# Eight pairs of an up projection by seven block products each, with weight sums kept in DRAM

## The chip, the cores and the metric

The kernel runs on one core of one Trainium2 chip. The metric is device time in microseconds (us), the median of three runs. Engines are named as in the profile: PE is TensorE (matmuls), PEld its weight loads, DVE VectorE, ACT ScalarE, POOL GpSimd, SP SyncE (it issues most DMAs). Each engine works its own queue in order; they meet through semaphores.

## What is computed

Two transformer-like blocks in sequence, in fp32, on 512 tokens (528 with 16 meta tokens in front) of width 1024. The change is in the feed-forward of the first block:

```python
h = h + rms_norm(mixed, norm_gains[layer, 1])
xn = rms_norm(h, norm_gains[layer, 2])
u = causal_depthwise_conv(xn @ w_up[layer], conv_w[layer], conv_b[layer])   # 1024 -> 2 x 2816, 3 taps
u_gate, u_val = jnp.split(u, 2, axis=-1)
ffn = (jax.nn.gelu(u_gate, approximate=True) * u_val) @ w_down[layer]       # 2816 -> 1024
h = h + rms_norm(ffn, norm_gains[layer, 3])
```

Ahead of it lie two attentions, their output projections with sigmoid gates, and `mixed = (...) @ w_out`. Behind it lies the second block, with a feed-forward of the same sizes, and adaptive modulation vectors from `silu(c) @ w_ada_2` (1024 -> 6144), which depend on nothing else and are computed on DVE bit by bit beside the first block.

## The kernel before

**Products in three parts.** Every fp32 product is made of three fp32r matmuls: each operand is split into a high part (a rounded copy, made by ACT) and a low part (the rest, made by DVE), and PE adds high x high, high x low and low x high (`three`, lines 601 to 603). Weights come in chunks of 1 MB (128 partitions x 2048 floats) in the order of `ORDER`, through two raw buffers: SP loads chunk n once chunk n - 2 is split (`weights`, L510 to L513), ACT copies it (L1608, once PE is done with chunk n - 2), DVE subtracts (L2332). `split_count(n)` is the value of the semaphores `w_hi` and `w_lo` at which chunk n is split.

**Order around the change.** After the attentions, fills 20 to 31 are left over of the gate projections (48 matmuls each) and output projections `y` (24 each): y 8, 9, gate 12, 13, y 10, 11, gate 14, 15, y 12 to 15. For a `y` DVE multiplies and adds (L2587, L2589), ACT makes the high part (L1848) and DVE the low part (L2592). At each even fill ACT and DVE split the next chunk; at fill 30 that is the first `wout` chunk. Then come four `wout` chunks of two tiles with 48 matmuls each, evacuated in turn by DVE (L2629) and ACT, then a norm, for which PE waits on DVE (L2640), and the up projection.

**Up projection.** 22 chunks, each a pair of a gate tile and a value tile of 128 columns; j = 0 to 43 numbers the tiles. A tile takes 8 row blocks x 3 products x 2 halves of 258 tokens. The input is not yet normalised: DVE's evacuation multiplies by the row norm (L2684), then does three taps of the convolution (L2689, L2692, L2695); ACT applies GELU (L1925), DVE multiplies gate and value (L2702). Four pairs of PSUM banks are in use in turn (`up_c` frees them). Once a pair DVE does one `ada` step of the modulation (L2568, from a 256 KB load into one of three buffers), and splits the next chunk but one. The down projection follows: 22 chunks of 0.5 MB in two groups of 11, PE 24 matmuls of 512 columns each; ACT and DVE narrow two rows of activations per turn (`narrow`, L1914 and L2665), and DVE does one or two `ada` steps.

**The second block's feed-forward** (`gu2`) already uses seven block products in 18 of its 22 pairs: (gate, value) x (two halves of the rows) x (two halves of the tokens) is a 2 x 2 x 2 product done with 7 multiplications of sums in place of 8. Its loop (L1557 to L1559 on PE) makes the four sums of weights on DVE (`sum_w`, L3110) in the same loop, the high and low parts of seven 512-column blocks (L2253 on ACT, L3122 on DVE), takes partial results out of PSUM on ACT (`keep`, L2285) and adds them on DVE (L3136, L3138). The blocks lie in a ring of eight places.

## Time and profile before

| | |
|---|---|
| median of three runs | 1527.98 us (1527.47 to 1529.26) |
| the profiled execution | 1527.86 us |
| its span, first to last instruction | 1526.1 us |
| mean granted PE clock | 0.995 |
| PE, DVE, ACT busy | 97%, 68%, 43% |
| fills 20 to 31 | about 358 to 406 us |
| `wout` | 406 to 453 us |
| up projection | 460 to 723 us |
| down projection | 723 to 849 us |
| block products of the second block | 1210 to 1389 us |
| DMA | 147.75 MB, mean 97 GB/s |

A row of the timeline gives start, duration, engine, line, operation, operands and count; in square brackets stands how long the engine sat idle before it and what ended that. A row of the waits gives total, times and the longest. A row of the stages gives for each engine the busy time and the instructions begun. Matmuls overlap, so their durations (0.28 us) say less than their distance.

### The profile page before, as it was taken

How to read it: one execution, taken by the hardware profiler on the slowest of the kernel's cores; microseconds unless marked ns; L12 is line 12 of the kernel's file. 1: busy time of each engine (PE TensorE's matmuls, PEld its weight loads, DVE VectorE, ACT ScalarE, POOL GpSimd, SP SyncE). 2: the span in 40 equal slices, each digit the busy share in tenths (PEclk: the TensorE clock that was granted, in tenths of full speed). 3: DMA queues.
4: the chain of work that ended last, by engine and by line, in shares of the span. 5: the costliest groups of instructions: out<-in, count | busy, mean ns of one | idle time of the engine just before them, and what ended most of it. 6: DMA issues, size and time to landing. Idle time of an engine off the chain costs nothing.

```text
span 1526.1 us, 27858 instructions
## 1 busy us (share of the span) xinstructions
PE 1478.5 (97%) x11729; PEld 1302.8 (85%) x11729; DVE 1037.5 (68%) x1481; ACT 654.6 (43%) x1052; POOL 23.8 (2%) x21
## 2 busy tenths in 40 slices
PE   9999999999999999999999899999989999999998
PEld 7988778889998999999788667768667999998876
DVE  5544458874547977777665776676778888885444
ACT  5343434343344222222343455546645555554353
POOL 0000000000000000000000020000000000000000
PEclk9999999999999999999999999999999999999999
DMA  5130124452322332232444212110113233322222
GB/s 187 57 135 29 43 74 137 158 164 79 125 84 77 114 129 105 104 132 77 147 152 157 70 60 101 56 36 28 43 42 111 84 111 112 111 98 83 86 94 83
DMA packets 37709, 147.75 MB, mean 97 GB/s; under 512 B 4177, under 2 KB 4433, under 8 KB 27857
## 3 DMA queue, kind: packets, MB, share of 16 engines
q1 hardware_dynamic: 36288, 142.76, 27.1%
q8 instruction: 93, 1.52, 0.4%
q10 hardware_dynamic: 1152, 2.16, 0.4%
q0 software_dynamic: 144, 1.05, 0.2%
q14 instruction: 32, 0.25, 0.1%
HBM read 143.86 MB, written 2.10 MB: 96 GB/s over the span
## 4 chain that ended last, share of the span: by engine, by line
PE 81%; DVE 10%; ACT 5%; issue 3%; DMA 1%; POOL 0%; ACTq 0%; DVEq 0%; SPq 0%
PE ps L601 18%; PE ps L602 18%; PE ps L603 18%; PE ps L1557 4%; PE ps L1558 4%; PE ps L1559 4%; DVE t L2332 2%; ACT t L1608 2%; PE ps L637 1%; PE ps L638 1%; PE ps L639 1%; PE ps L1263 1%; PE ps L1232 1%; PE ps L825 1%; DMA t<-in_XT 1%
## 5 line engine op out<-in xcount | busy, mean ns | idle before, releaser
L601 PE MATMUL ps<-t 128*128 128x258 f32 (+3 forms) x2144 | 683.4, 319 | 15.6 <-DVE t L2640 4.3
L602 PE MATMUL ps<-t 128*128 128x258 f32 (+3 forms) x2144 | 672.8, 314 | 0.0
L603 PE MATMUL ps<-t 128*128 128x258 f32 (+3 forms) x2144 | 672.6, 314 | 0.0
L601 PEld LDWEIGHTS ps<-t 128*128 128x128 f32 x2144 | 405.5, 189 | 60.1 <-issue 17.1
L603 PEld LDWEIGHTS ps<-t 128*128 128x128 f32 x2144 | 405.5, 189 | 26.1
L602 PEld LDWEIGHTS ps<-t 128*128 128x128 f32 x2144 | 405.2, 189 | 23.0
L2332 DVE TENSOR_TENSOR t<-t 128x1024 fp32r<-128x1024 f32 (+2 forms) x120 | 205.6, 1713 | 202.4 <-ACT t L1608 202.3
L1608 ACT ACTIVATE t<-t 128x1024 fp32r<-128x1024 f32 (+2 forms) x120 | 173.8, 1448 | 186.0 <-PE ps L603 171.7
L1557 PE MATMUL ps<-t 128*128 128x256 f32 x504 | 141.8, 281 | 0.1
L1559 PE MATMUL ps<-t 128*128 128x256 f32 x504 | 141.8, 281 | 0.0
L1558 PE MATMUL ps<-t 128*128 128x256 f32 x504 | 141.8, 281 | 0.0
L1557 PEld LDWEIGHTS ps<-t 128*128 128x128 f32 x504 | 95.1, 189 | 0.3 <-issue 0.3
L1558 PEld LDWEIGHTS ps<-t 128*128 128x128 f32 x504 | 95.1, 189 | 0.0
L1559 PEld LDWEIGHTS ps<-t 128*128 128x128 f32 x504 | 95.1, 189 | 0.0
L3122 DVE TENSOR_TENSOR t<-t 128x1024 fp32r<-128x1024 f32 (+1 forms) x79 | 78.8, 1004 | 20.3 <-ACT t L2253 20.3
L1925 ACT ACTIVATE t<-t 128x512 f32<-128x512 f32 x22 | 13.9, 632 | 152.8 <-DVE t L2695 152.8
L2253 ACT ACTIVATE t<-t 128x1024 fp32r<-128x1024 f32 (+1 forms) x79 | 68.9, 882 | 6.2 <-PE ps L603 3.7
L2568 DVE SCALAR_TENSOR_TENSOR t<-t 128x512 f32<-128x512 f32 x84 | 62.8, 748 | 3.9 <-DMA t<-in_W 1.0
L2684 DVE TENSOR_TENSOR t<-ps,t 128x516 f32<-128x516 f32 x44 | 30.5, 692 | 44.2 <-PE ps L603 41.2
L2665 DVE TENSOR_TENSOR t<-t 128x512 fp32r<-128x512 f32 x88 | 56.6, 685 | 1.2 <-ACT t L1914 1.2
L1914 ACT ACTIVATE t<-t 128x512 fp32r<-128x512 f32 x88 | 50.1, 616 | 3.2 <-DVE t L2702 3.2
L3110 DVE TENSOR_TENSOR t<-t 128x512 f32<-128x512 f32 x72 | 49.6, 688 | 1.3
(332 smaller groups left out, 1744.7 us busy)
## 6 DMA issues: line engine op xcount, KB each, us to landing
t<-in_W SPq DMA_DIRECT2D x74, 1024.0 KB, 4.8
t<-in_W SPq DMA_DIRECT2D x62, 512.0 KB, 3.3
t<-in_W SPq DMA_DIRECT2D x100, 256.0 KB, 3.6
t<-in_W SPq DMA_DIRECT2D x4, 644.0 KB, 3.7
t<-in_XT ACTq DMA_DIRECT2D x8, 264.0 KB, 8.4
out<-t SPq DMA_DIRECT2D x8, 256.0 KB, 2.7
t<-in_W SPq DMA_DIRECT2D x1, 1056.0 KB, 4.9
t<-in_ROPE POOLq DMA_DIRECT2D x1, 1024.0 KB, 5.2
```

The source lines that it names most:

```text
L601: pe.matmul(out, wh, xh, start=first, stop=False)
L602: pe.matmul(out, wh, xl, start=False, stop=False)
L603: return pe.matmul(out, wl, xh, start=False, stop=last)
L1557: pe.matmul(out, wh, xh[:, k, :], start=(k == 0 and b in (0, 1)), stop=False, skip_group_check=True)
L1558: pe.matmul(out, wh, xl[:, k, :], start=False, stop=False, skip_group_check=True)
L1559: ins = pe.matmul(out, wl, xh[:, k, :], start=False, stop=(k == 3), skip_group_check=True)
L1608: ac.activation(placed(whi_w, n), block_of(wraw_w, n), ACT.Copy).then_inc(S["w_hi"], 1)
L2253: ins = ac.activation(wfh[:, at:at + 512 * len(r)], src[:, a:a + 512 * len(r)], ACT.Copy)
L2332: dv.tensor_tensor(placed(wlo_w, n), block_of(wraw_w, n), placed(whi_w, n).bitcast(F), ALU.subtract).then_inc(S["w_lo"], 1)
L2568: dv.scalar_tensor_tensor(out=x, in0=raw(n)[:, :], scalar=condc[:, k:k + 1], in1=x, op0=ALU.mult, op1=ALU.add).then_inc(S["a_acc"], 1)
L2665: dv.tensor_tensor(al[v % 4][:, :], src[:, v % 22, :], ah[v % 4][:, :].bitcast(F), ALU.subtract).then_inc(S["an_lo"], 1)
L3122: ins = dv.tensor_tensor(wfl[:, at:at + w_], src[:, a:a + w_], wfh[:, at:at + w_].bitcast(F), ALU.subtract)
```

## The change

The first 14 pairs of the up projection stay as they are ("plain"). The last eight are made of seven block products of 12 matmuls each (`up_product`), so 84 matmuls for 96, and their operands are these:

- Activations: DVE makes the normalised input `zu` (`z_tile`), ACT and DVE its high and low parts and those of four sums (`b_high`, `b_low`, `turn_sum`, `turn_high`, `turn_low`), in the shadow of the plain pairs; two of the four sums are split only after the last plain tile, since they lie where `x2h`, `x2l` were.
- Weights: the four sums of blocks of each pair are made on DVE in place, well ahead: SP loads a chunk (`sums_load`), DVE does four operations (`up_sums`, the first seven units after the fills given in `SUM_FILLS`, the eighth at the second `wout` tile), SP stores it to a DRAM tensor (`sums_store`). Later SP loads the seven blocks of a pair from the weights and from that tensor into a ring of eight places (`up_load`), ACT and DVE make high and low parts (`up_high`, `up_low`).
- Results: ACT takes partial results out of PSUM (`up_keep`), DVE adds them (`up_gather`). The evacuation no longer multiplies by the norm in these pairs.

In all pairs the first tap moves from DVE to ACT (`first_tap`), and DVE's other taps come one tile later. The 22 `ada` steps of the up projection move to the down projection (`ADA_DOWN`, now up to three a turn: 28 in the first group of 11, 20 in the second), with their column sums on PE. SP issues the `rope` load in place of GpSimd. Buffers are placed anew.

```diff
+PLAIN_UP = 14
+FAST_UP = 22 - PLAIN_UP
...
+    return (7 * f + b + 4 * (UP0 % 2)) % 8
+def up_runs(f, bs):
...
+            def sums_store(i):
+                sp_.wait_ge(S["gu_x"], 4 * i + 4)
+                if i >= FOX_SUMS + 2:
+                    sp_.wait_ge(S[f"d_h{2 + i % 2}"], sums_landed(i - 2))
+                sp_.dma_start(SUMS[i], sums_buf(i)[:, :, :].rearrange("p a n -> p (a n)")).then_inc(S[f"d_h{2 + i % 2}"], 16)
...
+            def up_load(f, part):
+                at, width = W_AT["up", PLAIN_UP + f]
+                raw_ = W[128 * at:128 * (at + width)].rearrange("(p n) -> p n", p=128)
+                for bs in up_loads(f, part):
+                    for b in bs:
+                        i = 7 * f + b
+                        sp_.wait_ge(S["w_lo"], split_count(UP0 - 2) if i < 4 else split_count(UP0 - 1) if i < 8 else up_split(i - 8))
+                    o, p = 512 * up_place(f, bs[0]), 512 * (1, 2, 0, 1, 2, 0, 3)[bs[0]]
+                    src_ = raw_ if bs[0] in (0, 1, 5) else SUMS[f]
+                    sp_.dma_start(wrf[:, o:o + 512 * len(bs)], src_[:, p:p + 512 * len(bs)]
+                                  ).then_inc(S[f"d_h{2 * part + f % 2}"], 16)
 
...
+                    sums_load(1)
+                for i in {26: (0, 1), 27: (2,), 28: (3,), 29: (4, 5), 30: (6,), 31: (7,)}.get(n, ()):
+                    sums_store(i)
+                    if i + 2 < FAST_UP:
+                        sums_load(i + 2)
+            for i in range(PLAIN_UP - 2):
                 weights(AT["up", i] + 2)
-                for a in ADA_UP[i]:
-                    ada(a)
+            for i in (FAST_UP - 2, FAST_UP - 1):
+                sp_.wait_ge(S[f"d_h{2 + i % 2}"], sums_landed(i))
+            for f in range(FAST_UP):
+                for part in range(4):
+                    up_load(f, part)
+            for i in range(2):
+                weights(AT["down", i])
             for c in range(22):
                 weights(AT["down", c] + 2)
                 for a in ADA_DOWN[c]:
                     ada(a)
...
                     pe.wait_ge(S["pow"], 3)
                     spread_aside(TQ).then_inc(S["spr"], 1)
...
+            def up_product(f, b):
+                out = bank(4 * ((f + PLAIN_UP) % 2) + (3, 0, 1, 3, 1, 2, 3)[b], 258)
+                xh, xl, c = up_ops[b]
+                pe.wait_ge(S["w_lo"], up_split(7 * f + b))
+                if b == 0:
+                    pe.wait_ge(S["up_c"], 2 * PLAIN_UP + 2 * f - 2)
+                if b in (3, 4, 6):
+                    pe.wait_ge(S["keep"], 4 * f + {3: 1, 4: 2, 6: 3}[b])
+                if f == 0:
+                    pe.wait_ge(S["m_lo"], (12, 16, 17, 18, 16, 19, 20)[b])
+                at = 512 * up_place(f, b)
+                first = b in (0, 1, 2, 5)
+                for k in range(4):
+                    wh, wl = (x[:, at + 128 * k:at + 128 * k + 128] for x in (wfh, wfl))
+                    pe.matmul(out, wh, xh[:, k, c], start=(first and k == 0), stop=False, skip_group_check=True)
+                    pe.matmul(out, wh, xl[:, k, c], start=False, stop=False, skip_group_check=True)
+                    ins = pe.matmul(out, wl, xh[:, k, c], start=False, stop=(k == 3), skip_group_check=True)
+                ins.then_inc(S["mm_up"], 1)
+            for f in range(FAST_UP):
+                for b in range(7):
+                    up_product(f, b)
...
+            def first_tap(j):
+                i, part = j // 2, j % 2
+                col = i + 22 * part
+                if i >= 1:
+                    ac.wait_ge(S["up_a"], i)
+                ac.wait_ge(S["up_c"], j + 1)
+                ac.activation(uu[part][:, :], uc[part][:, 4:TQ], ACT.Identity, bias=V("cb", col), scale=V("cw", 3 * col + 2)
+                              ).then_inc(S["up_t"], 1)
...
+                gelu(i)
+            up_high(0, 2)
+            turn_high(2)
+                i, more = PLAIN_UP + f, f + 1 < FAST_UP
+                if f >= 1:
+                    up_keep(f - 1, 3)
+                    gelu(i - 1)
+                    first_tap(2 * i - 1)
+                up_keep(f, 0)
+                if more:
+                    up_high(f + 1, 0)
+                else:
                     narrow(0, 0, dh1, aF, "up_a")
                     narrow(0, 1, dh1, aF, "up_a")
-                if i == 1:
-                    split(AT["up", 3])
-                ac.wait_ge(S["up_u"], 6 * i + 3)
-                ac.activation(uu[0][:, :], uu[0][:, :], ACT.Gelu_apprx_tanh).then_inc(S["up_gl"], 1)
+                up_keep(f, 1)
+                if more:
+                    up_high(f + 1, 1)
+                up_keep(f, 2)
+                if more:
+                    up_high(f + 1, 2)
+                else:
+                    split(AT["down", 0])
+                first_tap(2 * i)
+                if more:
+                    up_high(f + 1, 3)
...
+            def up_sums(i, ops=(0, 1, 2, 3)):
+                a22, a11, a12, a21 = (sums_buf(i)[:, z, :] for z in range(4))
+                for o in ops:
+                    if o == 0:
+                        dv.wait_ge(S[f"d_h{i % 2}"], sums_landed(i))
+                    else:
+                        dv.wait_ge(S["gu_x"], 4 * i + o)
+                    out, x, y, op = ((a22, a21, a22, ALU.add), (a21, a11, a21, ALU.subtract), (a11, a22, a11, ALU.subtract),
+                                     (a12, a12, a11, ALU.subtract))[o]
+                    dv.tensor_tensor(out, x, y, op).then_inc(S["gu_x"], 1)
...
                 fill_b(f)
+                if f in SUM_FILLS:
+                    up_sums(SUM_FILLS[f])
...
                 split(AT["wout", c] + 1)
                 for i in range(2):
                     j = 2 * c + i
+                    if j == 1:
...
+            def up_low(f, part):
+                dv.wait_ge(S["w_hi"], up_split(7 * f + up_blocks(part)[0]))
+                for r in up_runs(f, up_blocks(part)):
+                    at = slice(512 * up_place(f, r[0]), 512 * up_place(f, r[0]) + 512 * len(r))
+                    ins = dv.tensor_tensor(wfl[:, at], wrf[:, at], wfh[:, at].bitcast(F), ALU.subtract)
+                ins.then_inc(S["w_lo"], 1)
...
+            def up_gather(f, part):
+                b = 4 * ((f + PLAIN_UP) % 2) + 2 * part
+                dv.wait_ge(S["up_u"], 2 * (2 * PLAIN_UP + 2 * f + part) - 2)
+                dv.wait_ge(S["keep"], 4 * f + 3 + part)
+                dv.wait_ge(S["mm_up"], 2 * PLAIN_UP + 7 * f + (5, 7)[part])
+                dv.tensor_tensor(halves(uc[part][:, :]), halves(up_k[part]), pair(b, 258), ALU.add).then_inc(S["up_c"], 1)
...
+            for j in range(2 * PLAIN_UP):
                 i, part = j // 2, j % 2
-                u, c, col = uu[part], uc[part], i + 22 * part
...
+                if j >= 2:
+                    dv.wait_ge(S["up_u"], 2 * j - 2)
+                dv.wait_ge(S["mm_up"], j + 1)
+                dv.tensor_tensor(halves(uc[part][:, :]), pair(2 * (j % 4), TQ // 2), halves(rst[:, 0:TQ]), ALU.mult
+                                 ).then_inc(S["up_c"], 1)
+                if 4 <= j < 12:
+                    z_tile(j - 4)
+                if j >= 1:
+                    taps(j - 1)
+                if j >= 2 and part == 0:
+                    gated(i - 1)
+                if 5 <= j < 13:
+                    b_low(j - 5)
+                if j in (13, 14):
+                    turn_sum(2 * j - 26)
+                    turn_sum(2 * j - 25)
+                if j in (15, 16):
+                    turn_low(j - 15)
+                if j == 2 * PLAIN_UP - 1:
+                    up_low(0, 0)
+                    up_low(0, 1)
+            for f in range(FAST_UP):
+                i, more = PLAIN_UP + f, f + 1 < FAST_UP
+                if f >= 1:
+                    up_gather(f - 1, 1)
+                    up_low(f, 3)
+                taps(2 * i - 1)
+                gated(i - 1)
+                if f == 0:
+                    up_low(0, 2)
+                    turn_low(2)
+                    up_low(0, 3)
+                    turn_low(3)
+                if more:
+                    up_low(f + 1, 0)
+                    up_low(f + 1, 1)
+                else:
...
-                if j >= 2:
-                    dv.wait_ge(S["up_u"], 3 * j - 3)
-                dv.wait_ge(S["mm_up"], j + 1)
...
-                dv.wait_ge(S["up_c"], j + 1)
-                dv.tensor_scalar(u[:, :], c[:, 4:TQ], V("cw", 3 * col + 2), V("cb", col), ALU.mult, ALU.add
-                                 ).then_inc(S["up_u"], 1)
...
-                if part == 1:
-                    for a in ADA_UP[i]:
-                        ada(a)
-                    dv.wait_ge(S["up_u"], 3 * j + 3)
-                    dv.wait_ge(S["up_gl"], i + 1)
-                    dv.tensor_tensor(aF[:, i, :], uu[0][:, :], u[:, :], ALU.mult).then_inc(S["up_a"], 1)
+                up_gather(f, 0)
+                if more:
+                    up_low(f + 1, 2)
+                else:
+                    split(AT["down", 0])
+                taps(2 * i)
+            up_gather(FAST_UP - 1, 1)
+            taps(43)
+            gated(21)
```

## Rows read from the trace of the kernel before

**Rows 1.** The page: busy time by engine, and the chain that ended last.
```profile
PE 1478.5 (97%) x11729; PEld 1302.8 (85%) x11729; DVE 1037.5 (68%) x1481; ACT 654.6 (43%) x1052; POOL 23.8 (2%) x21
PE 81%; DVE 10%; ACT 5%; issue 3%; DMA 1%; POOL 0%; ACTq 0%; DVEq 0%; SPq 0%
```

**Rows 2.** Stages: span, PE, PEld, DVE, ACT, POOL, granted clock, DMA share, GB/s.
```profile
500.00:720.00 220.00, 220.00 (x1884) 219.70 (x1883) 173.84 (x222) 48.82 (x41) 0.00 (x0) 1.00 0.31 111
1210.00:1389.00 179.00, 178.91 (x1512) 178.73 (x1511) 151.40 (x200) 101.14 (x169) 0.00 (x0) 1.00 0.30 104
```

**Rows 3.** Timeline of DVE, one pair of the up projection and the next.
```profile
699.75 0.69 DVE L2684 TENSOR_TENSOR t<-ps,t 128x516 f32<-128x516 f32 x1 [2.33 <-PE ps L603]
...
701.13 0.75 DVE L2692 SCALAR_TENSOR_TENSOR t<-t 128x512 f32<-128x512 f32 x1
701.92 0.75 DVE L2695 SCALAR_TENSOR_TENSOR t<-t 128x512 f32<-128x512 f32 x1
702.59 0.74 DVE L2568 SCALAR_TENSOR_TENSOR t<-t 128x512 f32<-128x512 f32 x1
...
711.31 0.70 DVE L2684 TENSOR_TENSOR t<-ps,t 128x516 f32<-128x516 f32 x1 [2.34 <-PE ps L603]
```

**Rows 4.** Timeline of DVE, a block-product pair of the second block.
```profile
1304.44 1.41 DVE L3110 TENSOR_TENSOR t<-t 128x512 f32<-128x512 f32 x2
...
1307.55 0.68 DVE L3122 TENSOR_TENSOR t<-t 128x512 fp32r<-128x512 f32 x1
1309.45 1.22 DVE L3122 TENSOR_TENSOR t<-t 128x1024 fp32r<-128x1024 f32 x1 [1.22 <-ACT t L2253]
```

**Rows 5.** Timeline of DVE, fills 24 to 30.
```profile
379.66 2.29 DVE L2332 TENSOR_TENSOR t<-t 128x2048 fp32r<-128x2048 f32 x1 [8.04 <-ACT t L1608]
...
387.75 1.23 DVE L2332 TENSOR_TENSOR t<-t 128x1024 fp32r<-128x1024 f32 x1 [0.18 <-ACT t L1608]
396.02 1.23 DVE L2332 TENSOR_TENSOR t<-t 128x1024 fp32r<-128x1024 f32 x1 [7.05 <-ACT t L1608]
397.33 0.69 DVE L2587 TENSOR_TENSOR t<-t,ps 128x516 f32<-128x516 f32 x1
...
402.40 0.70 DVE L2592 TENSOR_TENSOR t<-t 128x516 fp32r<-128x516 f32 x1 [0.77 <-ACT t L1848]
404.14 2.29 DVE L2332 TENSOR_TENSOR t<-t 128x2048 fp32r<-128x2048 f32 x1 [1.04 <-ACT t L1608]
```

**Rows 6.** Timeline of PE: the start of `wout`, the start of up.
```profile
406.48 0.38 PE L601 MATMUL ps<-t 128*128 128x258 f32 x1 [0.62 <-DVE t L2332]
...
460.38 0.55 PE L601 MATMUL ps<-t 128*128 128x258 f32 x1 [3.85 <-DVE t L2640]
...
464.17 0.39 PE L603 MATMUL ps<-t 128*128 128x258 f32 x1
464.38 0.29 PE L601 MATMUL ps<-t 128*128 128x258 f32 x1
```

**Rows 7.** The page: DMA issues, with KB each and us to landing.
```profile
t<-in_W SPq DMA_DIRECT2D x74, 1024.0 KB, 4.8
```

**Rows 8.** Timeline of ACT, a block-product pair of the second block.
```profile
1307.67 0.63 ACT L2300 ACTIVATE t<-t 128x512 f32<-128x512 f32 x1 [1.30 <-DVE t L3136]
1308.36 1.06 ACT L2253 ACTIVATE t<-t 128x1024 fp32r<-128x1024 f32 x1
1309.72 0.39 ACT L2285 ACTIVATE t<-ps 128x256 f32<-128x256 f32 x1 [0.30 <-PE ps L1559]
```

**Rows 9.** DMA rate over the first 30 us, in slices of 0.75 us.
```profile
GB/s 0 0 99 252 372 260 340 408 401 377 391 419 445 428 431 391 384 402 383 306 6 0 131 44 393 426 393 33 0 0 98 229 404 448 219 0 0 0 0 0
```

**Rows 10.** Timeline of DVE, the splits of two turns of the down projection.
```profile
775.74 1.23 DVE L2332 TENSOR_TENSOR t<-t 128x1024 fp32r<-128x1024 f32 x1 [2.77 <-ACT t L1608]
...
781.36 1.23 DVE L2332 TENSOR_TENSOR t<-t 128x1024 fp32r<-128x1024 f32 x1 [2.53 <-ACT t L1608]
```

**Rows 11.** Waits of PE between 700 and 860 us: total, times, longest.
```profile
PE ps L601 <- DVE t L2665: 0.6, 1, 0.6
```

310 lines of the change are left out of this document (224 added, 86 removed).

## Prediction

> **What bounds the kernel now.** I read the busy shares first [rows 1]: TensorE (PE) is busy 97% of the span and carries 81% of the chain that ended last, VectorE (DVE) only 68% and 10%. Then the two stages that matter: the up projection runs with PE busy for all of 220 us, and the second block's feed-forward, which already works by seven block products, for 178.91 of 179 us [rows 2]. In both, a microsecond less of PE is a microsecond less of span, as long as DVE (79% and 85% busy there) keeps ahead. So I count matmuls, and then walk DVE's and ScalarE's (ACT's) queues through each place that the change adds to.
>
> **PE's saving.** A pair of up tiles is 2 x 2 x 8 x 3 = 96 matmuls of 258 columns. DVE takes up the second tile of one pair at 699.75 and of the next at 711.31 [rows 3], so a pair costs 11.56 us, or 0.1204 us a matmul. A pair by seven block products is 7 x 4 x 3 = 84 such matmuls, 10.11 us. Eight pairs save 8 x 12 x 0.1204 = 11.56 us. That block products run at this pace is shown by the second block: 1512 matmuls of 256 columns in 179 us, 0.1184 us each [rows 2].
>
> The Trainium skill (TensorE: Matmul & The Clock Gate, "Wait — 56ns, not 53.3ns?") gives a warm matmul N ÷ 2.4 GHz and about 2.5 ns more; estimated from it, 258 columns are 110 ns and the saving 10.6 us. The rows show 120.4 ns, so I stay with 11.56.
>
> **The sums of weights, beside the output projections.** Added are eight units, each a 1 MB load, four DVE operations over 128x512, each waiting for the one before, and a 1 MB store. Two such operations in a row take 1.41 us in the second block [rows 4], so a unit is 2.85 us of DVE. Where has DVE room?
> - Units 0 and 1 follow fills 22 and 23. DVE is idle for 8.04 us before 379.66 [rows 5]; 5.7 us fit. Nothing.
> - Units 2 and 3 follow fills 25 and 26, in the idle 7.05 us before 396.02 [rows 5]. The split between them moves from 387.75 to 390.4 and ends at 391.6; the projection that reads it starts after 394. Nothing.
> - Units 4 and 5 follow fills 28 and 29, and here DVE has hardly any room: the two fills take it from 397.33 to 403.1, it waits 1.04 us, and splits the first `wout` chunk from 404.14 [rows 5]. PE waits for that split already and starts 0.62 us late, at 406.48 [rows 6]. With two units between: fill 28 to 400.15, unit 4 to 403.0, fill 29 to 405.85, unit 5 to 408.7, the split (2.2 us) to 410.9. PE starts `wout` at 411.0 in place of 406.5: **4.5 us lost**; only the 1.04 us of idle time covered anything.
> - Unit 6 follows fill 31, unit 7 the first evacuation of `wout`: fills 30 and 31 end near 416.5, unit 6 at 419.4, the next split at 421.6, and PE, started at 411.0 with 96 matmuls, asks for it at 422.5. Covered by 0.9 us.
>
> SyncE (SP) issues the stores and loads in order with the weight loads: a store waits for its sums, and the weight load behind it waits too. 1 MB lands 4.8 us after issue [rows 7], and each of these chunks is issued at least 7 us before ACT reads it, so that costs nothing unless the traffic backs up (rival below).
>
> **The way into the block products.** The low parts of the first two blocks (`up_low(0, 0)`) are coded at j = 27, behind DVE's wait for the last plain tile, that tile's evacuation, and the two taps of tile 26. From the tile's end at 0: evacuation 0.65 until the next may start, taps 0.79 + 0.67 [rows 3], a subtraction over 128x1024 1.22 [rows 4], in all 3.3, and 0.1 for the start: **3.4 us in which PE has nothing that it may do**. In the kernel before, the next pair's weights are split ahead of time. I walked the first block pair too: its operands come at 4.5, 7.3, 8.4, 9.6 and 10.8, each before PE, at 3.4 + 1.44 per block, asks; the tightest is ACT's second `up_keep`, at 8.5 against 9.2, which hangs on a load that can only be issued at 3.4. I put 0.2 on that.
>
> **PE's clock.** Both waits may cost more than their length. After the wait of 3.85 us before 460.38, matmuls follow each other at half the level: 18 of them take until 464.38, 4.0 us in place of 2.2, and only then is the spacing 0.12 again [rows 6]; 1.8 us lost. The bounds are 0 and some 2.5 for the wait of 5.1 us (4.5, and 0.6 that is there before), 0 and 1.8 for the one of 3.4. The nearest row is this one, so I take 1.7 for the first and, as the second is shorter and has dense work on both sides, 1.0: **2.7 us**.
>
> **In the block pairs.** DVE per pair: 3584 columns of low parts, 3 x 1.22 + 0.68 [rows 4]; two gathers 1.4, four taps 3.0, the product 0.7: 9.4 us of 10.11. The first taps go to ACT, the `ada` step goes to the down projection. ACT: high parts 3 x 1.06 + 0.63, four keeps of 0.39, GELU and two first taps at 0.63 [rows 8]: 7.3 us. I walked both queues through one pair: DVE waits 0.3 us for the fifth block and is done 0.3 us before the next gather may start; PE finds each operand at least 1 us early. Taken at nothing. If a wait for ACT comes on top, as the 1.22 us that DVE has once a pair in the second block [rows 4], a pair takes up to 10.6: at most 0.4 to 0.5 x 8, some 3.5 us. Loads rise to 7 x 256 KB in 10.1 us, 182 GB/s, against over 400 in the busiest slices [rows 9].
>
> **Edits at nothing.** In a plain pair DVE loses a first tap per tile and an `ada` step of 0.74, and gains at most 3 us of normalised and turned tiles, where it waits 2.34 us a pair now [rows 3]. In the down projection there are up to three `ada` steps a turn, at 0.8: with 2.35 for split and narrowing 4.8 of the 5.62 us cadence, where DVE waits 2.5 us now [rows 10]; were that cover gone, each 0.1 us a turn would cost 2 us over 22 turns. PE's column sums stay twelve. The rope load moves from GpSimd's queue to SP behind the same waits; behind it on SP are loads that wait for later splits anyway. At the end of up the narrowing has no `ada` step ahead of it, and the 0.6 us wait there [rows 11] may shrink by 0.2.
>
> **Sum:** -11.56 + 4.5 + 3.4 + 2.7 + 0.2 - 0.2 = **-1.0 us**. The profiled execution took 1527.86 us (span 1526.1 and 1.8 around it), 0.1 below the median of 1527.98. The median becomes 1527.0.
>
> **Rivals.**
> - *The waits are not there, or the clock is free* (20%). If DVE is through units 4 and 5 before PE asks, -11.56 + 3.4 + 1.0 = -7.2, 1520.8; if only the clock stays up, -11.56 + 4.5 + 3.4 = -3.7, 1524.3; with nothing lost, 1516.4. For it: all waits of PE here are short, and the clock is the one price that I can't count. Against: the orders of the queues are fixed in the code, and DVE has 1 us of idle time between 397.3 and 406.4.
> - *The traffic of the sums backs up* (18%), slower. From 390.4 (unit 2's sums done) to 405.85, where DVE needs unit 5's data, the queue must move store 2, load 4, the first `wout` chunk, store 3 and load 5: 5.24 MB in 15.4 us, 340 GB/s. Loads at the kernel's start ran at some 380 GB/s over 12 us [rows 9], which makes 13.8 us and 1.2 for the first bytes: just in time. The point from which it decides is that 340 GB/s. If stores run at half the pace (no row shows a large one), it is 3.15/0.38 + 2.1/0.19 + 1.2 = 20.5 us, 5 us late: 1532.
> - The skill (DMA: Bandwidth & Descriptors, "Where 436 GB/s comes from") holds one core's HBM traffic to about 358 GB/s; estimated from it the 5.24 MB take 14.6 us, late by some 0.4. Its chance is within this rival's.
> - *DVE bounds the block pairs* (7%): up to 3.5 us more, 1530.5. Against it: in the second block DVE is busy for 151.40 of 179 us, and PE misses 0.1 us [rows 2].
> - *The sums are not where the diff says, or the edit leaves 96 matmuls a pair* (2%): 1528.
>
> **How the numbers follow.** Forecast case 53%: 1527.0, its own range 1524 to 1530 (the clock's bounds of 0 to 4.3 for 2.7, and 1 us of bookkeeping). The range for 8 in 10 reaches down to the first rival's 1520.8 and up to the backed-up traffic: 1520.5 to 1532.5. A measurement here can tell about 0.2%, 3 us, from no change. Faster by more: the 20%, and the low end of the forecast, 0.28. Slower by more: the traffic, and some of the DVE case and of the forecast's top end, 0.20. Within: 0.52.
>
> **What would show it.** 96 matmuls fewer and block pairs every 10.1 us: the saving. One wait of PE of about 5 us before `wout`, near 406 to 411, for DVE's split behind two units of sums; if it is under 1 us, my order of DVE's queue is wrong. A wait of 3.4 us where the plain pairs end, released by the low parts of block 0. A half clock after either. No wait of DVE for data ahead of unit 5. The prediction is wrong if the plain pairs or the down projection show waits of PE that they did not have, or block pairs come at over 10.2 us.

## The result, and the profile after

| | before | after | ratio, 95% interval |
|---|---|---|---|
| median of 20 runs each | 1528.09 us | 1530.76 us | 1.0013, 1.0007 to 1.0019 |
| lowest to highest | 1527.47 to 1529.66 | 1527.35 to 1532.19 | |
| the profiled execution, its span | 1527.86, 1526.1 | 1532.19, 1530.3 | |

The changed kernel is 2.7 us slower, where a gain of 1.0 us was forecast: a change of sign, small but clear of its interval. That is within the 0.2% named ahead as "the same", and inside the range. The profiled execution is the slowest of the 20, so the account below, made on its trace, explains 4.3 us and not the 2.7 of the medians; which term is smaller in the median run is not known. Its mean granted clock, 0.990, is also the median of the 20 (0.986 to 0.992), beside 0.995 for the kernel before.

The page of the changed kernel, busy time and the chain that ended last, against [rows 1]:

```profile
PE 1470.8 (96%) x11633; PEld 1293.8 (85%) x11633; DVE 1069.8 (70%) x1520; ACT 719.6 (47%) x1167; POOL 23.0 (2%) x20
...
PE 77%; DVE 11%; ACT 5%; issue 3%; DMA 2%; POOL 0%; ACTq 0%; DVEq 0%; SPq 0%
```

The 96 matmuls are gone, and PE is busy 7.7 us less (1478.5 to 1470.8). Not 11.6: a matmul at half clock counts as busy twice as long. PE's share of the span fell from 97% to 96% and its share of the chain from 81% to 77%, so the saving was filled with waiting and with slower matmuls. Where, the timeline of PE says. The rows are the first operation behind each wait that the change touches (start, duration, operation, in brackets the idle time before it and its releaser):

```profile
412.66 0.58 PE L725 MATMUL ps<-t 128*128 128x258 f32 x1 [6.50 <-DVE t L2564]
...
468.94 0.55 PE L725 MATMUL ps<-t 128*128 128x258 f32 x1 [3.85 <-DVE t L2892]
...
640.83 0.58 PE L1236 MATMUL ps<-t 128*128 128x258 f32 x1 [3.44 <-DVE t L2970]
...
730.94 0.48 PE L725 MATMUL ps<-t 128*128 128x512 f32 x1 [0.69 <-DVE t L2917]
794.97 0.47 PE L725 MATMUL ps<-t 128*128 128x512 f32 x1 [0.39 <-DVE t L2917]
...
863.50 0.47 PE L725 MATMUL ps<-t 128*128 128x512 f32 x1 [0.93 <-DVE t L3067]
```

The wait before `wout` was 0.62 us, at 406.48 [rows 6], and is 6.50. The way into the block products has its 3.44 us. The wait of 3.85 us at the start of up is as before. The rows at 412.66, 468.94, 730.94 and 863.50 cut the span into stages. For the kernel before the same rows stand at 406.48 and 460.38 [rows 6], at 728.95 (the wait of [rows 11]) and at 858.84. The third cut lies at the second turn of the down projection, so "up" holds one turn of 24 matmuls that belongs to down. Every kernel of this study is cut so:

| kernel | to `wout` | `wout` | up | down, to the second block | the rest | span |
|---|---|---|---|---|---|---|
| before | 406.48 | 53.90 | 268.57 | 129.89 | 667.3 | 1526.1 |
| after | 412.66 | 56.28 | 262.00 | 132.56 | 666.8 | 1530.3 |
| difference | +6.18 | +2.38 | -6.57 | +2.67 | -0.5 | +4.2 |

Now the walk that the prediction made through DVE's queue ahead of `wout`, as the timeline of DVE has it, against [rows 5]:

```profile
397.66 0.69 DVE L2835 TENSOR_TENSOR t<-t,ps 128x516 f32<-128x516 f32 x1
...
400.46 2.86 DVE L2641 TENSOR_TENSOR t<-t 128x512 f32<-128x512 f32 x4
403.24 0.69 DVE L2835 TENSOR_TENSOR t<-t,ps 128x516 f32<-128x516 f32 x1
...
407.54 2.87 DVE L2641 TENSOR_TENSOR t<-t 128x512 f32<-128x512 f32 x4 [1.41 <-DMA t<-in_W]
410.33 2.28 DVE L2564 TENSOR_TENSOR t<-t 128x2048 fp32r<-128x2048 f32 x1
```

L2641 is a unit of sums, L2564 the split. The order and the durations are those of the prediction: unit 4 behind fill 28, unit 5 behind fill 29, the split only then. One thing is new, the 1.41 us in which DVE waits for the load of unit 5. The traffic rival had said that, and it came true by that much: 1.4 us late, not the 5 us that it priced.

Last, the granted clock, in the windows of PE behind the wait for `wout` and behind the wait for the block products (window, its length, busy time and matmuls, granted clock, DMA share, GB/s):

```profile
411.00:412.00 1.00, 0.00 (x0) 0.64 1.02 434
...
416.00:417.00 1.00, 1.00 (x7) 0.50 1.02 434
...
640.00:641.00 1.00, 0.17 (x1) 0.50 0.03 8
641.00:642.00 1.00, 1.00 (x5) 0.50 0.16 37
646.00:647.00 1.00, 1.00 (x7) 0.60 0.58 221
647.00:648.00 1.00, 1.00 (x10) 1.00 0.08 29
```

At 0.50 PE is granted 1.2 GHz of its 2.4. Windows of 1 us laid over the whole span show four such stretches of 6.8 us: from about 411.3, 465.9, 640.0 and 855.0. The kernel before has two, of 6.8 us from 457.6 and of 3.4 from 853.5. Both also end at half clock, the changed kernel in its last 2.9 us and the kernel before in its last 3.6.

### The profile page after: what moved, and what is told of

Same layout as the page of the kernel before. It is cut to its first block, busy times and chain, and to the rows that moved or that the text cites. A ratio compares the mean times of both kernels' runs of the same rounds, so it can differ in the third digit from the quotient of the medians.

```text
span 1530.3 us, 27958 instructions
## 1 busy us (share of the span) xinstructions
PE 1470.8 (96%) x11633; PEld 1293.8 (85%) x11633; DVE 1069.8 (70%) x1520; ACT 719.6 (47%) x1167; POOL 23.0 (2%) x20
## 3 DMA queue, kind: packets, MB, share of 16 engines
q10 hardware_dynamic: 1152, 2.16, 0.4%
## 4 chain that ended last, share of the span: by engine, by line
PE 77%; DVE 11%; ACT 5%; issue 3%; DMA 2%; POOL 0%; ACTq 0%; DVEq 0%; SPq 0%
PE ps L725 16%; PE ps L727 15%; PE ps L726 15%; PE ps L1706 4%; PE ps L1704 4%; PE ps L1705 4%; DVE t L2564 2%; ACT t L1755 2%; PE ps L1236 2%; PE ps L1238 2%; PE ps L1237 2%; DMA t<-in_W 1%; PE ps L761 1%; PE ps L762 1%; PE ps L763 1%
## 5 line engine op out<-in xcount | busy, mean ns | idle before, releaser
L725 PE MATMUL ps<-t 128*128 128x258 f32 (+3 forms) x1888 | 611.7, 324 | 23.4 <-DVE t L2564 10.5
L727 PE MATMUL ps<-t 128*128 128x258 f32 (+3 forms) x1888 | 600.3, 318 | 0.0
L726 PE MATMUL ps<-t 128*128 128x258 f32 (+3 forms) x1888 | 599.6, 318 | 0.0
L725 PEld LDWEIGHTS ps<-t 128*128 128x128 f32 x1888 | 357.6, 189 | 68.6 <-issue 17.6
L727 PEld LDWEIGHTS ps<-t 128*128 128x128 f32 x1888 | 357.0, 189 | 26.4
L726 PEld LDWEIGHTS ps<-t 128*128 128x128 f32 x1888 | 357.9, 190 | 23.2
L2564 DVE TENSOR_TENSOR t<-t 128x1024 fp32r<-128x1024 f32 (+2 forms) x112 | 187.2, 1672 | 191.8 <-ACT t L1755 191.7
L1755 ACT ACTIVATE t<-t 128x1024 fp32r<-128x1024 f32 (+2 forms) x112 | 158.3, 1414 | 156.3 <-PE ps L727 144.8
L1704 PEld LDWEIGHTS ps<-t 128*128 128x128 f32 x504 | 94.8, 188 | 0.3 <-issue 0.3
L1705 PEld LDWEIGHTS ps<-t 128*128 128x128 f32 x504 | 94.8, 188 | 0.0
L1706 PEld LDWEIGHTS ps<-t 128*128 128x128 f32 x504 | 94.6, 188 | 0.0
L2072 ACT ACTIVATE t<-t 128x512 f32<-128x512 f32 x44 | 35.6, 815 | 88.4 <-DVE t L2937 67.3
L2931 DVE SCALAR_TENSOR_TENSOR t<-t 128x512 f32<-128x512 f32 x88 | 65.9, 749 | 5.7 <-ACT t L2072 4.1
L1236 PE MATMUL ps<-t 128*128 128x258 f32 x224 | 64.7, 289 | 3.4 <-DVE t L2970 3.4
L2816 DVE SCALAR_TENSOR_TENSOR t<-t 128x512 f32<-128x512 f32 x84 | 62.9, 749 | 5.4 <-DMA t<-in_W 0.3
L1237 PE MATMUL ps<-t 128*128 128x258 f32 x224 | 64.6, 288 | 0.0
L1238 PE MATMUL ps<-t 128*128 128x258 f32 x224 | 64.5, 288 | 0.0
```

The source lines that it names most:

```text
L725: pe.matmul(out, wh, xh, start=first, stop=False)
L726: pe.matmul(out, wh, xl, start=False, stop=False)
L727: return pe.matmul(out, wl, xh, start=False, stop=last)
L1236: pe.matmul(out, wh, xh[:, k, c], start=(first and k == 0), stop=False, skip_group_check=True)
L1237: pe.matmul(out, wh, xl[:, k, c], start=False, stop=False, skip_group_check=True)
L1238: ins = pe.matmul(out, wl, xh[:, k, c], start=False, stop=(k == 3), skip_group_check=True)
```

## Experiments

All comparisons below are with runs of the kernel before on the same chip and in the same session. Its median was 1528.48 beside e1, e2, e3 and e12, 1528.60 beside e6, w1, w2 and best_order, and 1529.02 beside best_two and e5. "The changed kernel" was not run again there, so differences from it compare two sessions.

**1. The sum units placed later (e1).**

```diff
-SUM_FILLS = {22: 0, 23: 1, 25: 2, 26: 3, 28: 4, 29: 5, 31: 6}
+SUM_FILLS = {22: 0, 23: 1, 25: 2, 26: 3, 31: 4}
...
-                    if j == 1:
-                        up_sums(7)
+                    if j in (1, 3, 5):
+                        up_sums(5 + j // 2)
...
-                for i in {26: (0, 1), 27: (2,), 28: (3,), 29: (4, 5), 30: (6,), 31: (7,)}.get(n, ()):
+                for i in {26: (0, 1), 27: (2,), 28: (3,), 30: (4,), 31: (5,), 32: (6,), 33: (7,)}.get(n, ()):
```

> The changed kernel with sum units 4 and 5 taken from fills 28 and 29 (they stood ahead of VectorE's split of the first wout chunk): unit 4 goes to fill 31, units 5, 6 and 7 to the output-projection tiles 1, 3 and 5; the DMA issues follow in the same order. Theory (VectorE's order makes the wait): the wait of the first wout product falls from 6.50 to about 0.6 us (-5.9), and the stretch at half clock behind it goes with it (-2.4, the excess of the first tile of wout): about 1522.5 against 1530.8. Rival A (the traffic of the sums is late, whatever VectorE does): the loads of units 4 and 5 stay where they are, so the wait stays above 3 us and its releaser is a DMA; 1527 to 1530. Rival B (the clock falls there anyway): -5.9 alone, 1524.9, half clock still in the windows behind the wait.

Measured: 1522.92 us, 5.6 under the kernel before (ratio 0.9962, 0.9949 to 0.9974). Its first `wout` product and the first block product, in the timeline of PE:

```profile
407.41 0.39 PE L725 MATMUL ps<-t 128*128 128x258 f32 x1 [0.64 <-DVE t L2564]
...
633.52 0.39 PE L1236 MATMUL ps<-t 128*128 128x258 f32 x1 [3.44 <-DVE t L2970]
```

The wait is gone, and so is the stretch at half clock behind it (`wout` takes 54.22 us; the 0.3 us over the 53.90 of before come with the next stretch, which begins at 457.1, 0.7 us ahead of PE's wait there). The loads of units 4 and 5 stand where they stood and hold nobody up. The theory holds to half a microsecond on the median, and one edit of placement turns a loss of 2.7 us into a gain of 5.6.

**2. DVE's work of units 4 and 5 nearly taken out (e3).**

```diff
-                a22, a11, a12, a21 = (sums_buf(i)[:, z, :] for z in range(4))
+                n = 16 if i in (4, 5) else 512
+                a22, a11, a12, a21 = (sums_buf(i)[:, z, 0:n] for z in range(4))
```

> The changed kernel with VectorE's eight operations of units 4 and 5 cut from 512 to 16 columns (so the sums of these two pairs are mostly left out); loads, stores and semaphores stay. Theory (VectorE's time and the late load of unit 5, in one queue): unit 5 still waits for its load, which came at 407.5 us, but the split of the first wout chunk follows it at about 407.9 instead of 410.3: the wait of the first wout product is about 4.1 instead of 6.5, and the time 1528.3, with the half clock still there. Rival (VectorE's work is all of it): the wait falls to about 1 us, 1523. Rival (traffic is all of it): wait and time stay, 6.5 and 1530.8.

Measured: 1527.89 us (ratio 0.9999, 0.9989 to 1.0008), the wait of PE 4.42 us, near the 4.1 expected. In the timeline of DVE unit 5 takes 0.80 us and waits 3.47 for its load:

```profile
408.23 0.80 DVE L2642 TENSOR_TENSOR t<-t 128x16 f32<-128x16 f32 x4 [3.47 <-DMA t<-in_W]
408.95 2.28 DVE L2564 TENSOR_TENSOR t<-t 128x2048 fp32r<-128x2048 f32 x1
```

So of the lost time one part is DVE's work and one is the load, and both act only because unit 5 stands ahead of the split in one queue: in e1 the same load holds up nobody.

**3. Only unit 5 moved behind the split (e6).**

```diff
-SUM_FILLS = {22: 0, 23: 1, 25: 2, 26: 3, 28: 4, 29: 5, 31: 6}
+SUM_FILLS = {22: 0, 23: 1, 25: 2, 26: 3, 28: 4, 30: 5, 31: 6}
```

> The changed kernel with only unit 5 moved, from fill 29 to fill 30, so behind the split of the first wout chunk; unit 4 stays ahead of it. Theory: unit 5's 2.87 us and the 1.41 us for which it waited for its load leave the wait: 6.50 - 4.28 = 2.2 us; the time falls by 4.3, to 1526.5, and by 2.4 more, to 1524.1, if 2.2 us are too short for the clock to fall. Rival (traffic late whatever VectorE does): over 4 us wait left, 1529.

Measured: 1527.07 us (ratio 0.9990, 0.9981 to 0.9999). The wait is 3.35 us, not 2.2, which was a miss. The timeline of DVE tells why:

```profile
402.77 0.68 DVE L2835 TENSOR_TENSOR t<-t,ps 128x516 f32<-128x516 f32 x1
...
406.69 2.29 DVE L2564 TENSOR_TENSOR t<-t 128x2048 fp32r<-128x2048 f32 x1 [1.04 <-ACT t L1755]
```

The idle 1.04 us ahead of the split is there again, as in [rows 5], 2.5 us later. It isn't slack. ACT makes the high half of the `wout` chunk (L1755) behind its own share of fill 29 (L1995, at 404.21), and that follows DVE's part of the same fill. So a delay of fill 29 on DVE passes through ACT to the split at full size. Unit 4 cost 3.35 - 0.62 = 2.73 us, nearly all of its 2.86, where the expectation had taken the 1.04 us off. Unit 5 cost 6.50 - 3.35 = 3.15 us, near the 3.24 of its 2.87 of work and 1.41 for the load, less the 1.04 that only unit 5 could use. Moving unit 5 has a price of its own, one tile later: DVE's evacuation in `wout` (L2881) now comes late, and PE waits 0.74 us where the changed kernel waits 0.16 (the row of e6's timeline of PE):

```profile
423.10 0.36 PE L725 MATMUL ps<-t 128*128 128x258 f32 x1 [0.74 <-DVE t L2881]
```

**4. The disputed wait by itself, in the kernel before (w1, w2).** No sums and no traffic of sums, only DVE work at the same places. For w2:

```diff
                 fill_b(f)
+                if f in (28, 29):
+                    dv.wait_ge(S["k_pv"], 18)
+                    for z in range(4):
+                        dv.tensor_tensor(held[:, z, :], h[:, z, 0:512], h[:, z + 4, 0:512], ALU.add)
```

w1 has it at fill 28 alone.

> The kernel before, with four more additions of 128x512 on VectorE (the work of one sum unit, into a buffer nobody reads) behind fill 28, and nothing else of the change: no traffic. Theory (each 2.87 us of VectorE work ahead of the split of the first wout chunk delays it, less the idle time of 1.04 us it had, and a wait is followed by half clock once it is long enough): the wait of the first wout product grows from 0.62 to about 2.2 us, +1.6; whether the clock falls behind 2.2 us is what this run tells: 1530.0 without, up to 1532.4 with it. Rival (only the traffic of the sums matters): no change, 1528.4.

> The same with eight additions, four behind fill 28 and four behind fill 29 (the work of sum units 4 and 5), no traffic. Theory: the wait of the first wout product is about 5.1 us (+4.5, the sum of the prediction) and a stretch of some 6 to 7 us at half clock follows it, worth 2.4 us: +6.9, 1535.3. Rival (the clock falls only where the DMA is loaded too): +4.5, 1533. Rival (only traffic matters): 1528.4.

Measured: w1 1532.20 us (ratio 1.0022, 1.0013 to 1.0031), w2 1534.48 (1.0037, 1.0024 to 1.0050). First products of `wout` in the timelines of w1 and of w2, and below each the windows that begin there (columns as above):

```profile
410.15 0.39 PE L604 MATMUL ps<-t 128*128 128x258 f32 x1 [2.95 <-DVE t L2335]
...
409.00:411.00 2.00, 0.85 (x7) 1.00 0.00 0
411.00:413.00 2.00, 2.00 (x19) 1.00 0.87 266
```

```profile
410.21 0.58 PE L604 MATMUL ps<-t 128*128 128x258 f32 x1 [4.23 <-DVE t L2335]
...
409.00:411.00 2.00, 0.79 (x3) 0.50 0.00 0
411.00:413.00 2.00, 2.00 (x12) 0.50 0.84 246
413.00:415.00 2.00, 2.00 (x11) 0.52 0.66 279
415.00:417.00 2.00, 2.00 (x19) 1.00 0.00 0
```

Placement alone, with no byte of added traffic, gives 2.3 and 3.6 us of wait. For w1 the expectation of 2.2 us was a miss, for the reason found in e6: the 1.04 us of idle time was still there, ahead of the split at 407.80. For w2 the time came out 0.8 us under the 1535.3 expected. The four additions, which here do not wait for one another, take 2.49 us; in a real unit, where they do, 2.86. With that the expected 5.1 us becomes 2 x 2.49 - 1.04 + 0.62 = 4.6, against 4.23 measured. Behind 2.95 us of waiting the clock stayed up, behind 4.23 it fell and `wout` took 55.97 us instead of 53.90: 2.1 us, and the fall (at 408.1) came while no DMA ran (0 GB/s from 404 to 411 us). The windows of w1 also hold a surprise that is not of this place: its clock fell at 187.1 us, long before anything that was edited, and its `wout` begins 1.3 us later than its wait explains. Only some 0.5 us of that is the clock's; more on that at the end.

**5. The way into the block products in the order of due times (e2).** On DVE the first three low parts move ahead:

```diff
+                if j == 2 * PLAIN_UP - 1:
+                    up_low(0, 0)
+                    up_low(0, 1)
                 if j >= 2:
                     dv.wait_ge(S["up_u"], 2 * j - 2)
...
+                if j == 2 * PLAIN_UP - 1:
+                    up_low(0, 2)
                 if j >= 1:
                     taps(j - 1)
...
-                if j == 2 * PLAIN_UP - 1:
-                    up_low(0, 0)
-                    up_low(0, 1)
+            turn_low(2)
+            up_low(0, 3)
+            turn_low(3)
+            up_low(1, 0)
```

and on ACT:

```diff
                     up_high(0, 0)
                     up_high(0, 1)
+                    up_high(0, 2)
+                    turn_high(2)
                 first_tap(2 * i + 1)
+                if i == PLAIN_UP - 1:
+                    up_keep(0, 0)
                 gelu(i)
-            up_high(0, 2)
-            turn_high(2)
+            up_keep(0, 1)
             up_high(0, 3)
             turn_high(3)
```

The calls are taken out where they stood. In the later pairs, too, DVE now makes the first low part of the next pair ahead of `gated`, where it stood behind it; best_order and best_two have that as well.

> The changed kernel with the way into the block products put in the order of due times: VectorE's low halves of the first two parts ahead of the evacuation of the last plain tile, the third part and the turned operands ahead of the taps, and the low half of the second pair's first part ahead of tile 27's taps; ScalarE copies the first kept product ahead of the gelu. Theory: the 3.4 us wait in front of the first block product falls to 0.3 or less, some 0.3 to 0.5 us come back as small waits in the first three pairs, and the half clock behind it (about 2.9 us) goes: about -5.9, 1524.9. Rival A (VectorE is full there: it ran from 637.5 to 652.4 us with 0.2 us idle): the wait only moves, to the second or third pair, 1 to 1.7 us of it, and the clock may still fall: -2 to -3, 1528. Rival B (the clock falls without the wait): -3.0, 1527.8.

Measured: 1531.06 us (ratio 1.0012, 1.0004 to 1.0021): no gain. Rival A had the place right and both sizes too small (1 to 1.7 us back, 1528). The timeline of PE has the first block product, and the wait that took the place of the old one:

```profile
637.54 0.39 PE L1236 MATMUL ps<-t 128*128 128x258 f32 x1 [0.32 <-DVE t L2975]
...
655.78 0.36 PE L1236 MATMUL ps<-t 128*128 128x258 f32 x1 [2.62 <-ACT t L2109]
```

3.44 us became 0.32, and 2.62 came back one pair later, released by ACT's copy of the kept product (L2109). That copy stands behind the first tap of tile 29, which needs DVE's gather, which was late. In this profile the half clock behind the old wait is missing, and up takes 260.00 us against 262.00. That is not shown to be the edit's doing: in e6, which keeps the wait of 3.44 us, it is missing too, and up takes the same 260.00. The median shows no gain at all.

**6. Both edits (e12).**

> The edits of e1 and e2 together, the output being complete: the version meant to beat both kernels. Theory (two separate waits, each with its own stretch at half clock): the two gains add up, -8.3 - 5.9 = -14.2: about 1516.6, 0.75% under the kernel before; what is left of the 11.56 us of removed products shows as nearly all of them. Rival (the gains share something: the clock falls elsewhere once it doesn't fall here): -9 to -10, 1521.

Measured: 1523.41 us (ratio 0.9960, 0.9948 to 0.9973). The gains do not add up. The theory, that they would (1516.6), failed, and the rival's 1521 was too low as well: on the median the second edit, as it stood, gave nothing beyond e1's 1522.92. The profile has 2.63 us at the same place in the second pair. It is of the quickest of the five executions, 1519.71 us at a mean clock of 0.996; the other four took 1522.8 to 1523.7 at 0.992 to 0.994. So its row in the table below shows less time at half clock than the median has.

**7. The way in carried on (best_order, best_two).** The edits of e12 and of experiment 8; ACT and DVE go through pairs 0 and 1 in this order:

```diff
+            up_keep(0, 1)
             up_high(0, 3)
+            up_keep(0, 2)
             turn_high(3)
-            for f in range(FAST_UP):
+            for part in range(3):
+                up_high(1, part)
+            up_keep(0, 3)
+            up_keep(1, 0)
+            first_tap(2 * PLAIN_UP)
+            first_tap(2 * PLAIN_UP + 1)
+            up_high(1, 3)
+            up_keep(1, 1)
+            gelu(PLAIN_UP)
...
+            turn_low(2)
+            taps(2 * PLAIN_UP - 1)
+            up_low(0, 3)
+            turn_low(3)
+            up_low(1, 0)
+            gated(PLAIN_UP - 1)
+            up_gather(0, 0)
+            up_low(1, 1)
+            up_gather(0, 1)
+            up_low(1, 2)
+            taps(2 * PLAIN_UP)
```

> The two edits of e12, with the way in carried over the second pair too (ScalarE copies the kept products of pairs 0 and 1 ahead of the next first taps, VectorE gathers both tiles of the first pair before it takes the taps of the second), and the last group of ada sums of the down stage back at its turn 9. The output is complete. Theory: e12's 2.6 us wait in the second pair falls to at most 0.5, the wait of the norm sums behind the down stage from 2.2 to 1.6: -2.7 against e12, 1520.5 beside its 1523.4. Rival (VectorE is full, so the wait moves on to the third pair): 1 to 2 us come back there, 1522.5.

Measured: 1518.74 us (ratio 0.9935, 0.9923 to 0.9948). The wait left the second pair and 1.42 us of it came up in the third, released by the same copy; the rival was right on the place, not on the time (1522.5). The time is 1.8 us under the theory's too. How much of the gain over e12 is the order and how much the edit of experiment 8 was not taken apart. For best_two that copy was moved too:

```diff
                     up_keep(f - 1, 3)
+                    if f == 2:
+                        up_keep(2, 0)
                     gelu(i - 1)
                     first_tap(2 * i - 1)
-                    up_keep(f, 0)
+                    up_keep(f, 0 if f > 2 else 1)
```

> best_order with one step more: ScalarE copies the first kept product of the third pair ahead of that pair's gelu, and the second right behind the first tap. The output is complete. Theory: the 1.42 us wait in the third pair falls to 0.2 or less: about 1517.4 beside the 1518.7 of best_order; three quarters to nine tenths of the 11.56 us of removed products then show. Rival (VectorE is behind by more than ScalarE's order explains): 1 us comes back in the fourth pair, 1518.5.

Measured: 1518.56 us (ratio 0.9932, 0.9920 to 0.9945), 10.5 us under the kernel before. The median hardly moved from best_order's 1518.74, so the last step isn't shown by it (against the kernel before in its own session it is 0.6 us more); the trace shows it. The view of the waits lists these for block products in its up stage (total, times, longest):

```profile
PE ps L1236 <- DVE t L2986: 0.3, 1, 0.3
PE ps L1236 <- ACT t L2109: 0.3, 1, 0.3
```

**8. The last group of `ada` sums back at turn 9 (e5).**

```diff
-                if g == 1 and c in (2, 5, 8):
+                if g == 1 and c in (2, 5, 9):
...
-                    ada_sums(9 + c // 3, 0, 4 * (c // 3))
+                    ada_sums(9 + c // 4, 0, 4 * (c // 4))
```

> The changed kernel with the last group of ada sums of the down stage at turn 9 of its second half, where the kernel before had it, and not at turn 8; nothing else. Theory: the wait of the norm sums behind the down stage falls from 2.16 to 1.6 us (-0.6), the rest of the stage stays: 1530.2, which this measurement can hardly tell from 1530.8, so the row decides. Rival (the moved ada steps cost more than their place: 2 us): under 1529.

Measured: 1529.48 us (ratio 1.0004, 0.9995 to 1.0013). The row of the norm sums behind the down stage, of the changed kernel and then of e5:

```profile
855.19 1.04 PE L769 MATMUL ps<-t 128*32 128x1 f32 x64 [2.16 <-DVE t L2573]
```

```profile
853.42 0.70 PE L769 MATMUL ps<-t 128*32 128x1 f32 x64 [1.61 <-DVE t L2573]
```

2.16 fell to 1.61 us, as expected; the time lies between the theory's 1530.2 and the rival's 1529, too near both to decide. The down stage lost 1.44 us in all (132.56 to 131.12), and the other 0.9 is not shown to be the edit's. The stretch at half clock there is 3.4 us long in e5 against 6.8 in the changed kernel, but it is 3.4 in e1, e3 and e12 too, without the edit. And best_order and best_two, with the edit, took 131.98 and 131.84: some 0.6 less than the changed kernel.

The stages of all kernels, cut as above:

| kernel | to `wout` | `wout` | up | down | the rest | median, less before in its session |
|---|---|---|---|---|---|---|
| before | 406.48 | 53.90 | 268.57 | 129.89 | 667.3 | |
| after | 412.66 | 56.28 | 262.00 | 132.56 | 666.8 | +2.7 |
| e1 | 407.41 | 54.22 | 260.88 | 132.18 | 666.8 | -5.6 |
| e3 | 411.29 | 56.08 | 261.87 | 131.94 | 665.0 | -0.6 |
| e6 | 409.03 | 55.98 | 260.00 | 132.55 | 666.8 | -1.5 |
| w1 | 410.15 | 53.92 | 268.54 | 130.17 | 667.2 | +3.6 |
| w2 | 410.21 | 55.97 | 268.58 | 130.17 | 667.3 | +5.9 |
| e2 | 413.10 | 55.68 | 260.00 | 132.56 | 666.9 | +2.6 |
| e12 | 406.43 | 53.92 | 260.03 | 132.46 | 665.1 | -5.1 |
| best_order | 406.51 | 53.91 | 258.76 | 131.98 | 666.8 | -9.9 |
| best_two | 406.33 | 54.37 | 257.87 | 131.84 | 665.0 | -10.5 |
| e5 | 413.22 | 55.64 | 260.88 | 131.12 | 666.8 | +0.5 |

## Why the prediction was right and wrong

**The saving: right.** The matmuls went from 11729 to 11633, 96 fewer. The first gathers of the pairs in the changed kernel's timeline of DVE:

```profile
661.19 0.69 DVE L2979 TENSOR_TENSOR t<-t,ps 128x516 f32<-128x516 f32 x1 [0.33 <-PE ps L1238]
...
671.30 0.69 DVE L2979 TENSOR_TENSOR t<-t,ps 128x516 f32<-128x516 f32 x1 [0.17 <-PE ps L1238]
...
681.42 0.69 DVE L2979 TENSOR_TENSOR t<-t,ps 128x516 f32<-128x516 f32 x1 [0.32 <-PE ps L1238]
```

A pair every 10.11 us, the number forecast, with DVE waiting 0.3 us for PE as walked and PE waiting for nobody. The rival of a DVE that bounds the pairs is out. best_two is the other side of it: with the waits gone, up takes 257.87 us, 10.7 less than before. The estimate from the Trainium skill (TensorE: Matmul & The Clock Gate, "Wait — 56ns, not 53.3ns?") was 110 ns a matmul. The trace does not agree: the pair gives 10.11 / 84 = 120.4 ns again, so the rows of before were the better guide.

**The wait ahead of `wout`, "4.5 us lost": right in mechanism, too small.** It measured 5.88 (6.50 less the 0.62 of before). The walk through DVE's queue was exact up to unit 5. It failed where it let DVE take that unit up at once: the load came 1.41 us late. The claim that SP's traffic "costs nothing unless the traffic backs up", and "No wait of DVE for data ahead of unit 5", were wrong by that much; e1 and e3 show that the load matters only through the unit's place in the queue. The split of the wait is 2.73 for unit 4 and 3.15 for unit 5 (e6). From 390.4 to 405.85 the changed kernel moved 348 GB/s, more than the 340 named as the point of decision, and the load was still late. So 5.4 MB moved by then, and not all of it was on the prediction's list of 5.24: the `wout` chunk behind load 5 was issued while load 5 was under way. The issues of the two in SP's timeline, and the time of load 5 from issue to landing:

```profile
394.94 0.58 SPq L605 DMA_DIRECT2D t<-in_W  x1
397.65 0.33 SPq L595 DMA_DIRECT2D t<-in_W  x1
...
t<-in_W SPq DMA_DIRECT2D x1, 1024.0 KB, 12.6
```

**The way in, "3.4 us": right,** to 0.04. The 0.2 put on the first block pair did not show: PE waits for nothing between 640.83 and 730.94. What the prediction did not see is that the 3.4 us isn't the price of one misplaced call. e2 and best_order show a backlog of DVE and ACT: turned operands, taps and low parts of two pairs fall due together, and each place cleared shows the next wait, 2.6 us in the second pair, then 1.4 in the third.

**"PE's clock, 2.7 us": this is the step that failed.** In the profiled execution the two stretches cost 2.38 us behind `wout`'s wait (56.28 against 53.90) and 2.48 behind the way in. The second number is from the last plain tile's end to the third cut: 93.55 us in the changed kernel, 91.07 in e6, which has the same 3.44 us wait at full clock. Together that is 4.9, above the upper bound of 4.3: the first lies just inside its 2.5, for which no row stood, the second outside its 1.8. The term was sized from a single row and shaved to 1.0 for the shorter wait with the argument that it "has dense work on both sides". No run bears that out: with the same work on both sides the same wait cost 0 in e6, 1.4 in e1 and e5, 2.4 in e3 and 2.5 here. So the mistake is less the number than that one number was given, where the runs show a price that differs from profile to profile; that this profile drew nearly the highest for both is in part luck. But it is no peculiarity of the profile: the median of the 20 mean clocks is the same 0.990, against 0.995 before, so most runs spent about as long at half clock.

**Down and its end, "taken at nothing": wrong by 1.9 us.** The down stage is 2.67 us longer. Some 0.9 of it only moved over from up, with 64 column sums of the `ada` steps (192 in the stage against 128, 2.6 against 1.7 us busy). Losses are 0.39 us before 794.97, a wait that the kernel before does not have and that the prediction had named as a sign of being wrong; 0.58 at the norm sums, which e5 gets back; and, just ahead of the stage, 0.10 more before the second turn (0.69 against 0.59, where the prediction had a gain of 0.2): 1.07 us. The rest, 0.8, stands beside the longer stretch at half clock, 6.8 us against 3.4, but is not shown to be all its price: e1, e3 and e12, with the same down code and 3.4 us, are only 0.1 to 0.6 us shorter (131.94 to 132.46), and w1, with the down code of before and 6.8 us, is only 0.28 longer than the kernel before. The remainder is open.

**The sum with what was measured:** -11.56 + 5.88 + 3.44 + 4.86 + 1.07 + 0.83 = +4.5. With 0.3 by which PE came later to the wait before `wout`, and less the 0.5 by which the rest of the span came out shorter, it is +4.3, beside 4.2 between the spans. Of the 4.3 + 1.0 us that the prediction missed by in the profiled execution, 1.4 is the late load, 2.2 the clock and 1.9 the down stage. For the medians, where it missed by 3.7, the terms can't be told apart. The first rival (waits not there) is out by the same rows; the traffic rival held for 1.4 of the 5 us that it priced.

## What to carry to other kernels

Work that is added "beside" a stage on an engine with strict order should be put behind the operation that starts the next stage, not ahead of it: the same eight units cost some 8 us less after four of them moved a few lines (+2.7 against -5.6, each beside the kernel before). Idle time ahead of such an operation is slack only if what ends it does not itself hang on the delayed engine; follow the releaser one step back before subtracting it. And where a new form of a loop begins, walk every queue through the first three rounds and not only to the first product, because a backlog of preparation shows one wait at a time.
